# Six slots for expert weights, with the residual rows kept in DRAM while the experts run

### What is the reference?

```python
def _layer(...):                       # D_MODEL 1024, 32 experts of width 256, two of them for each token
    ...
    x = x + g1 * (merged @ w_o)        # the residual rows, "x1" in the kernel
    h2 = _rmsnorm(x, n2) * (1 + sc2) + sh2
    x = x + g2 * _apply_moe(h2, ...)
    ...

def _moe(h, w_rg, b_rg, w_re, b_re, w1, w3, w2):
    ...
    a = jnp.einsum('td,edf->tef', h, w1)
    b = jnp.einsum('td,edf->tef', h, w3)
    hid = jax.nn.silu(a) * b * comb.astype(h.dtype)[:, :, None]
    return jnp.einsum('tef,efd->td', hid, w2)

y_prompt = _rmsnorm(xp, final_g)
```

### What was edited?

x1 is no longer kept in SBUF. A ring of two buffers of 1024 columns takes the rows, each tile is stored to `x1_dram` when its sum is made, and all nine tiles are loaded back behind the twenty-eighth `down`. The room goes to two more slots of weights; slots, scratch tiles and the tables of the final sum are laid out anew, the loads of the final sum's tables are issued at the end of the experts, and the loops over experts take six at a time. The first expert's weights are issued in three pieces from tile 0 of the projection on.

```diff
+        x1_dram = nc.dram_tensor("x1_dram", [TA, D], F32, kind="Internal").ap()
-            _, D_e0, D_e1, D_e2, _, D_e3, _ = pieces("G", (8256, 6144, 6144, 6144, 9216, 6144, 5160), same, F32)
+            _, D_e1, D_e2, D_e3, D_e0, D_e4, D_e5, _ = pieces("G", (8256,) + (6144,) * 6 + (2088,), same, F32)
-        x1 = R2[:, 0:9 * D].rearrange("p (t c) -> p t c", t=9)
+        x1n = [M[:, 32832 + j * D:32832 + (j + 1) * D] for j in range(2)]
+        x1 = M[:, 14400:14400 + 9 * D].rearrange("p (t c) -> p t c", t=9)
-        we = [D_e0, D_e1, D_e2, D_e3]
+        we = [D_e0, D_e1, D_e2, D_e3, D_e4, D_e5]
...
+            def x1_rows(t, slot, rows=P):
+                sp.wait_ge(s["x1_r"], t + 1)
+                sp.dma_start(x1_dram[bass.ds(t * P, rows), :], x1n[slot][0:rows]).then_inc(s[X1_SEM[slot]], 16)
-            def next_rows(t):
+            def next_rows(t, slot):
                 sp.wait_ge(s["x1_r"], t + 1)
                 sp.dma_start(xt, A["x"][bass.ds(t + 1, 1)].rearrange("o p c -> (o p) c")).then_inc(s["xr_in"], 16)
+                x1_rows(t, slot)
                 out_rows(t)
...
-            with sp.Fori(0, 6) as t:
-                next_rows(t)
+            next_rows(0, 0)
+            weights13(0, 0, 0)
+            next_rows(1, 1)
+            weights13(0, 0, 1)
+            next_rows(2, 0)
+            weights2(0, 0)
+            next_rows(3, 1)
+            next_rows(4, 0)
+            next_rows(5, 1)
             sp.wait_ge(s["m_c"], 5)
             sp.wait_ge(s["m_lo"], 6)
-            weights(0, 0)
-            weights2(0, 0)
-            with sp.Fori(6, NT) as t:
-                next_rows(t)
-            sp.wait_ge(s["wo_mm"], NT + 1)
             weights(1, 1)
             weights2(1, 1)
+            next_rows(6, 0)
+            next_rows(7, 1)
+            sp.wait_ge(s["wo_mm"], NT + 1)
+            weights(2, 2)
+            weights2(2, 2)
+            x1_rows(NT, 0, NS)
             out_rows(NT, NS)
-            weights(2, 2)
             weights(3, 3)
-            sp.wait_ge(s["lg_r"], NT + 1)
+            sp.wait_ge(s[X1_SEM[0]], X1_AT[0] + 16 * (NT // 2 + 1))
+            sp.wait_ge(s[X1_SEM[1]], X1_AT[1] + 16 * (NT // 2))
+            weights(4, 4)
+            weights2(4, 4)
+            sp.wait_ge(s["route_mm"], RM["slots1"])
             weights2(3, 3)
-            sp.wait_ge(s["xg_in0"], 16)
-            weights2(2, 2)
+            weights(5, 5)
+            weights2(5, 5)
 
             def refill(b, slot):
-                sp.wait_ge(s["u_done"], 2 * (b - 4) + 1)
+                sp.wait_ge(s["u_done"], 2 * (b - 6) + 1)
                 weights13(b, slot, 0)
-                sp.wait_ge(s["u_done"], 2 * (b - 4) + 2)
+                sp.wait_ge(s["u_done"], 2 * (b - 6) + 2)
                 weights13(b, slot, 1)
 
             def refill2(b, slot):
-                sp.wait_ge(s["s2"], b - 3)
+                sp.wait_ge(s["s2"], b - 5)
                 weights2(b, slot)
...
+            sp.wait_ge(s["s2"], 28)
+            for t in range(NT + 1):
+                r = P if t < NT else NS
+                sp.dma_start(x1[0:r, t, :], x1_dram[P * t:P * t + r, :]).then_inc(s["x_in3"], 16)
...
-            def resid(t, slot, rows=P):
+            def resid(t, slot, stored, rows=P, first=False):
                 dve.wait_ge(s["wo_mm"], t + 1)
-                xd = x1[0:rows, bass.ds(t, 1), :].rearrange("p o c -> p (o c)")
+                if not first:
+                    dve.wait_ge(s[X1_SEM[slot]], X1_AT[slot] + 16 * stored)
+                xd = x1n[slot][0:rows]
...
             hidden_out(NE - 1)
+            act.dma_start(FG, A["fg"].to_broadcast([P, D])).then_inc(s["tab_in"], 16)
+            table(G2, 5, P)
+            act.dma_start(G2s, mod_dram[1:9, 5 * D:6 * D]).then_inc(s["tab_in"], 16)
             rows_back(NE - 2, 0, 16 * (NE // 2 - 1))
...
             dve.wait_ge(s["tab_in"], 112 + 48)
+            dve.wait_ge(s["x_in3"], X1_BACK_AT + 16 * (NT + 1))
```

More of the change, by code:

```diff
@@ L125, in build @@
             B_lo, _, B_w, _, B_m, _, B_m0, _ = pieces("B", (8256, 8256, 8192, 11200, 3072, 1024, 1024, 6184), same)
-        C_x, C_w0, C_w1, C_w2, _, C_w3, _, C_h2, _ = pieces("C", (8256, 6144, 6144, 6144, 9216, 6144, 1024, 2048, 2088), ctx)
+        C_x, C_w1, C_w2, C_w3, C_w0, C_w4, C_w5, _ = pieces("C", (8256,) + (6144,) * 6 + (2088,), ctx)
         R0, R1, R2 = (M[:, a:b] for _, a, b in bounds)
@@ L288, in build @@
         slot_y = work[0:CAP, 2048:2048 + NE]
-        cnt, nbx = R0[:, 7816:7848], R0[:, 7848:7880]
+        CM = P + 1024
+        cnt, nbx = const[:, CM:CM + 32], const[:, CM + 32:CM + 64]
         SUM_PAD = NE // 2
-        sums = [R0[:, 7680 + (SUM_PAD + NE) * j:7680 + (SUM_PAD + NE) * (j + 1)] for j in range(2)]
+        sums = [const[:, CM + 64 + (SUM_PAD + NE) * j:CM + 64 + (SUM_PAD + NE) * (j + 1)] for j in range(2)]
         incl, free = sums[1][:, SUM_PAD:], sums[0][:, SUM_PAD:]
-        emap = R0[0:1, 7552:7552 + NOVER + 1]
+        emap = const[0:1, CM + 160:CM + 160 + NOVER + 1]
@@ L294, in build @@
+        RS = M[:, 26688:26688 + 16384]
         thr_t = work[:, D:D + NE * MAXOV].rearrange("p (e j) -> p e j", e=NE)
-        blk_t = R1[0:1, 13400:13400 + NOVER * NE].rearrange("p (b e) -> p b e", b=NOVER)
+        blk_t = RS[0:1, 13400:13400 + NOVER * NE].rearrange("p (b e) -> p b e", b=NOVER)
         N2 = 2 * (NT + 1)
-        pos, ge, adj = (R1[:, 6144 + 288 * j:6144 + 288 * (j + 1)].rearrange("p (t e) -> p t e", t=9) for j in range(3))
-        prod18 = R1[:, 7008:7008 + 576].rearrange("p (t j e) -> p t j e", t=9, j=2)
@@ L300, in build @@
-        pf, nblk18, place18 = (R1[:, 7600 + 32 * j:7600 + 32 * j + N2] for j in range(3))
+        pos, ge, adj = (RS[:, 6144 + 288 * j:6144 + 288 * (j + 1)].rearrange("p (t e) -> p t e", t=9) for j in range(3))
+        prod18 = RS[:, 7008:7008 + 576].rearrange("p (t j e) -> p t j e", t=9, j=2)
+        pf, nblk18, place18 = (RS[:, 7600 + 32 * j:7600 + 32 * j + N2] for j in range(3))
         def r1(n, k):
-            return R1[:, n:n + N2 * k].rearrange("p (t e) -> p t e", t=N2)
+            return RS[:, n:n + N2 * k].rearrange("p (t e) -> p t e", t=N2)
@@ L304, in build @@
         past, inblk, atplace, tokblk = r1(8192, NBLK + 1), r1(9216, NBLK), r1(10240, CAP), r1(12288, NBLK)
-        slot_yo = R1[0:CAP, 14080:14080 + NOVER]
-        we = [D_e0, D_e1, D_e2, D_e3]
-        we_lo = [C_w0, C_w1, C_w2, C_w3]
-        h13, h2w, h2e = C_x[:, 0:4096], C_h2[:, :], C_x[:, 0:2048]
+        slot_yo = RS[0:CAP, 14080:14080 + NOVER]
+        we = [D_e0, D_e1, D_e2, D_e3, D_e4, D_e5]
+        we_lo = [C_w0, C_w1, C_w2, C_w3, C_w4, C_w5]
+        h13, h2w, h2e = C_x[:, 0:4096], C_x[:, 6016:8064], C_x[:, 0:2048]
@@ L310, in build @@
         xT_hi = C_x[:, 4096:4096 + KD * CAP].rearrange("p (k t) -> p k t", k=KD)
         xT_lo = C_x[:, 4864:4864 + KD * CAP].rearrange("p (k t) -> p k t", k=KD)
-        hid, sgh = R0[0:CAP, 5632:5632 + DE], R0[0:CAP, 5888:5888 + DE]
-        hidT_hi = C_x[:, 6144:6144 + 2 * CAP].rearrange("p (f t) -> p f t", f=2)
-        hidT_lo = C_x[:, 6336:6336 + 2 * CAP].rearrange("p (f t) -> p f t", f=2)
+        hid, sgh = work[0:CAP, 2048:2048 + DE], work[0:CAP, 2048 + DE:2048 + 2 * DE]
+        hidT_hi = C_x[:, 5632:5632 + 2 * CAP].rearrange("p (f t) -> p f t", f=2)
@@ L315, in build @@
+        hidT_lo = C_x[:, 5824:5824 + 2 * CAP].rearrange("p (f t) -> p f t", f=2)
         xg = [hrow, const[:, P:P + D]]
@@ L322, in kcols @@
             return w[:, 0:4096].rearrange("p (w k f) -> p k w f", w=2, k=KD)[:, k]
-        G2, FG = G1, R0[:, 6528:6528 + D]
-        G2s = work[0:NS, 2 * D:3 * D]
-        yg = R1[:, :].rearrange("p (t j c) -> p t j c", t=NT + 1, j=2)
+        FG, G2, G2s = M[:, 42048:42048 + D], M[:, 43072:43072 + D], M[0:NS, 44096:44096 + D]
+        yg = M[:, 23616:23616 + 18 * D].rearrange("p (t j c) -> p t j c", t=NT + 1, j=2)
         yo = R0[:, 0:2 * D].rearrange("p (s c) -> p s c", s=2)
@@ L383, in end @@
                 self.base, self.n = 0, self.at + rounds * self.per
-        W13_IN = ("w13_in", "ada_in")
-        W13_AT = (0, (16 * ADA1, 16 * ADA1, 32 * ADA1, 64))
+        W13_SEM = (("w13_in0", "w13_in1", "w13_in2", "w13_in3", "lw_in0", "lw_in1"),
+                   ("ada_in0", "ada_in1", "ada_in2", "wo_in0", "wo_in1", "wo_in2"))
+        W13_AT = (0, 0, 0, 0, 24 * KD, 24 * KD), (16 * ADA1, 16 * ADA1, 32 * ADA1, 64, 32, 32)
+        W2_SEM = "w2_in0", "w2_in1", "w2_in2", "w2_in3", "wy_in0", "wy_in1"
+        W2_AT = 0, 0, 0, 0, 24 * KD, 24 * KD
+        X1_SEM, X1_AT = ("crow_in", "const_in"), (16, 48)
+        X1_BACK_AT = 64
         def w13_in(u, slot):
-            return s["wo_in0" if u and slot == 3 else f"{W13_IN[u]}{slot}"]
+            return s[W13_SEM[u][slot]]
         def w13_count(u, slot, n):
-            return 16 * n + (W13_AT[1][slot] if u else 0)
+            return 16 * n + W13_AT[u][slot]
         for n in ("const_in misc_in crow_in c_step ada_in0 ada_in1 ada_in2 ada_w "
```

(135 more changed lines are left out.)

### What did one profiled run look like?

The page is one execution under the profiler, slowest core; times in us unless marked ns, Lnnn a source line. Parts: engine busy times, 40 slices in busy tenths (PEclk is TensorE's granted clock), DMA queues, the critical chain, the costliest instruction groups (busy, mean ns, idle before and its releaser), DMA issues.

```text
span 1288.5 us, 18502 instructions
## 1 busy us (share of the span) xinstructions
PE 1194.7 (93%) x7009; PEld 954.0 (74%) x7009; DVE 810.9 (63%) x1438; ACT 572.0 (44%) x916; POOL 141.3 (11%) x166
## 2 busy tenths in 40 slices
PE   5899999999997999999999999996699999889966
PEld 3787677676775798999999998884477777666622
DVE  2837756666565445534444564557599999888837
ACT  6433433333234124323333431112388888777732
POOL 2100000000000000000000001100122222343111
PEclk9899999999997999999999999998699999999977
DMA  9622242222402213333435741246799999999664
GB/s 353 261 81 93 84 164 86 92 93 81 165 20 88 104 63 128 117 131 114 142 104 184 255 166 70 85 172 236 248 363 370 361 366 347 358 354 364 249 248 166
DMA packets 59570, 242.43 MB, mean 188 GB/s; under 512 B 8416, under 2 KB 17064, under 8 KB 48746
## 3 DMA queue, kind: packets, MB, share of 16 engines
q1 hardware_dynamic: 51090, 220.16, 47.5%
q0 software_dynamic: 7488, 18.16, 4.2%
q10 hardware_dynamic: 928, 3.28, 0.7%
HBM read 224.81 MB, written 24.72 MB: 194 GB/s over the span
## 4 chain that ended last, share of the span: by engine, by line
PE 77%; SPq 7%; DVE 6%; DMA 5%; issue 2%; ACT 2%; POOL 0%; POOLq 0%; DVEq 0%; ACTq 0%
PE p L1798 15%; PE p L2058 11%; PE p L2178 9%; PE p L2068 5%; PE psS L2099 4%; PE psS L2197 4%; PE p L1994 4%; SPq L560 4%; PE psS L2058 4%; SPq L552 3%; PE p L2099 3%; DMA G<-in_we 2%; PE psS L2068 2%; DMA M<-in_w_ada 1%; PE psS L1861 1%
## 5 line engine op out<-in xcount | busy, mean ns | idle before, releaser
L1798 PE MATMUL p<-A 128*128 128x512 f32 (+2 forms) x888 | 230.6, 402 | 2.6 <-ACT M L863 1.4
L2178 PE MATMUL p<-C 128*96 128x512 f32 x768 | 194.1, 405 | 13.4 <-DVE C L1679 13.4
L1798 PEld LDWEIGHTS p<-A 128*128 128x128 f32 (+1 forms) x888 | 147.4, 175 | 54.6 <-issue 11.4
L2178 PEld LDWEIGHTS p<-C 128*96 128x96 f32 x768 | 122.4, 165 | 69.5 <-issue 23.0
L1569 DVE TENSOR_TENSOR C<-G,C 128x2048 fp32r<-128x2048 f32 x64 | 146.1, 2282 | 21.4 <-ACT C L1013 21.4
L2058 PE MATMUL p<-A,B 128*128 128x384 f32 (+1 forms) x864 | 141.5, 322 | 3.1 <-DVE I L1360 3.1
L2058 PEld LDWEIGHTS p<-A,B 128*128 128x128 f32 x864 | 138.2, 190 | 3.3 <-issue 3.3
L1013 ACT CAST C<-G 128x2048 fp32r<-128x2048 f32 x62 | 118.8, 1917 | 18.1 <-DMA G<-in_we 12.5
L2197 PE MATMUL psS<-C 128*96 128x512 f32 x384 | 95.8, 398 | 2.0 <-DVE C L1691 2.0
L918 ACT CAST B<-F 128x2048 fp32r<-128x2048 f32 x24 | 45.8, 1910 | 88.7 <-DMA F<-in_lift 88.7
L1450 DVE TENSOR_TENSOR work<-p,work 128x384 f32<-128x384 f32 (+1 forms) x36 | 18.6, 516 | 101.7 <-PE psS L2068 54.9
(11 more groups left out here) (323 smaller groups left out, 2040.5 us busy)
## 6 DMA issues: line engine op xcount, KB each, us to landing
G<-in_we SPq DMA_DIRECT2D x96, 1024.0 KB, 22.3
F<-in_lift SPq DMA_DIRECT2D x24, 1024.0 KB, 4.9
M<-in_w_ada SPq DMA_DIRECT2D x8, 2048.0 KB, 8.0
M<-in_lift SPq DMA_DIRECT2D x24, 512.0 KB, 3.6
M<-in_x SPq DMA_DIRECT2D x17, 512.0 KB, 3.7
D<-in_w_qkv SPq DMA_DIRECT2D x4, 2048.0 KB, 8.3
M<-y_dram SPq DMA_DIRECT2D x8, 1024.0 KB, 11.8
M<-in_rope SPq DMA_DIRECT2D x36, 192.0 KB, 2.4
```

The costliest lines, as they stand in the source:

```text
L1798: last = mm(out, x[k][:, t0:t0 + rows], y(k), start=k == 0 and j == 0, stop=k == KD - 1 and j == 2)
L2178: last = mm(up_bank[slot % 2][0:CAP, :], x[:, k, :], kcols(w, k), start=k == 0 and j == 0, stop=k == KD - 1 and j == 2)
```

### What were the times without the change?

| what | value |
|---|---|
| time, median of 3 runs | 1290.88 us (1290.32 to 1292.68) |
| profiled execution | 1290.32 us, span 1288.5 us |
| busy share of the span, PE, DVE, ACT | 93%, 63%, 44% |
| moved by all DMA queues | 242.43 MB, mean 188 GB/s |
| raw weights of the experts, 96 DMAs of 1024 KB | median 22.3 us from issue to landing |
| last tile of the projection: its matmuls begin | 879.63 us |
| last matmul of the last `up` ends | 1223.66 us |
| last `down` ends | 1231.57 us |
| gather of the first combined rows lands | 1242.19 us |

### Did it help?

Change in run time: -0.53%.

The changed kernel takes 1283.45 us (median of 5 runs, 1282.54 to 1284.6) where the kernel before takes 1290.88 (5 runs, 1289.37 to 1295.68). The ratio is 0.9947, 95% interval 0.9927 to 0.9967: faster by 0.33% to 0.73%. The profiled execution of after took 1282.54 us, span 1280.6 us.

A forecast was written before the change was run, and what follows sets the result against it. DMA rate was taken to bound the later experts, TensorE those from expert 2 to 17. 1290.9 - 12.3 (TensorE's pace kept) + 3.3 (gather 3, tables 0.3) = 1281.9; predicted 1281.5 us, range 1277 to 1287.

The forecast's parts named there:

- DMA sets the pace of the last 14 experts: Expert 17 to 31: weight DMAs hold experts to 10.1 us each; at TensorE's 9.23 us expert 31 starts 12.3 us sooner.
- six places leave 14 us to spare: Expert loop: 26 experts loaded after 921 us at 10.2 us each end near 1186 us, 14 us before expert 31's need.
- moving expert 0's weights and storing x1 during the projection is free: Projection: expert 0's weights and 4.2 MB of x1 stores fit into idle DMA time, with DMA at 0.54; no cost added.
- the first gather would cost 3 us more behind 4 MB of weights: First gather before the experts: 4.45 us between nearly drained queues, now meeting 4 MB of weights; 3 us added.
- the tables moved to the end cost 0.3 us: End of the experts: loading the final sum's tables there adds perhaps 0.3 us.
- The sum: Whole kernel: 1290.9 - 12.3 + 3.3 = 1281.9 us.
- The rival, that stores and loads ahead of VectorE would cost 2 us per tile: Projection: one shared queue ahead of VectorE loses 2 us in each of eight tiles, 16 us, 1298 us; slower 0.06.

### Why was the prediction right in its direction, and which of its steps were off?

The main cause of the gain is the lead of the weights over TensorE. With all of the change in place but only four experts' weights in flight instead of six, the kernel took 1294.48 us, 11.0 us more than the changed kernel's 1283.45 and 3.8 more than the kernel before measured beside it (1290.64). The gain of some 7 us is thus 11 from the two further places, less what the rest of the change costs. By the traces, counted from the first matmul of the projection, it is 10.1 less 5.8.

Point by point:

- **That DMA sets the pace of the last 14 experts, and that TensorE's pace would be 12.3 us shorter from expert 2 to 31: right.** The stretch went from 280.1 to 267.9 us, 12.2 us less; PE was busy for 120 of 120 us between 1080 and 1200 us, at a DMA rate no higher than before. The Trainium skill, "DMA: Bandwidth & Descriptors", "Specifications", puts the limit of HBM for one core, half of what two cores share, at about 358 GB/s. The 357 and 348 GB/s of this stretch lie there; the 364 GB/s of the stretch from 940 to 1080 us lie a little above, so it is no sharp bound here.
- **That six places leave 14 us to spare: wrong, this is the step that failed.** It took all queued work as done by 921 us and then 10.2 us per expert without a gap, so the last weights would land near 1186 us. In the trace the full places left DMA at 0.68 from 920 to 940 us, since a place could be loaded again only once its expert's `up` was through. SyncE issued the last two parts of `up` weights at 1171.7 and 1173.0 us, and they landed 27.8 and 29.0 us after issue:

```profile
L565 SPq DMA_DIRECT2D G<-in_we x2: 498/882/1267, 1171.7 to 1173.0; - x2
...
DMA to landing us min/median/max: 27.8/28.4/29.0
```

  That is at 1199.5 and 1202.0 us. ScalarE's casts of them begin at

```profile
1200.90 1.92 ACT L1045 CAST C<-G 128x2048 fp32r<-128x2048 f32 x1
...
1204.86 1.93 ACT L1045 CAST C<-G 128x2048 fp32r<-128x2048 f32 x1
```

  so they were there 1.4 and 2.9 us ahead, not 14; the last `down` weights, issued at 1184.0 us, landed at 1207.9, 5.2 us ahead of their cast. From 921 us to 1202 us it is 10.8 us per expert for 26 experts, though the idle DMA time from 920 to 940 us is only some 6 us of the 16 by which 1186 was missed; what makes up the rest is open. With five experts in flight, which by the estimate should have done nearly as well, the stretch from expert 2 to expert 31 took 276.8 us, 8.9 more. That the error did not reach the predicted time was luck: six happened to be enough.
- **That moving expert 0's weights and storing x1 during the projection is free: right.** From the first matmul of the projection to the issue of the first gather it is 146.7 us in both traces, with DMA at 0.82 in place of 0.54 between 840 and 860 us. The load back of x1 was issued from 1188.4 to 1205.4 us and stands nowhere in the chain.
- **That the first gather would cost 3 us more behind 4 MB of weights: right in kind, too small in size.** It took 8.67 us instead of 4.45, and by expert 2's start 4.85 us were lost. The kernel before had held its last 1 MB of first weights until the gather had landed, and the change took that wait out. With the 4 MB held likewise, the gather took 4.22 us and the kernel 1280.17 us, 3.3 us less.
- **That the tables moved to the end cost 0.3 us: 0.6 us.** ScalarE issued them ahead of the copy that frees the last `down`'s banks; with SyncE issuing them the `down` began 0.6 us sooner after the last `up`.
- **Not foreseen: the last `down` at a low clock.** Its twelve matmuls took 4.55 us instead of 2.99. The windows over them (us; PE, PEld, DVE, ACT, POOL busy; clock, DMA share, GB/s) show a granted clock of 0.66 after,

```profile
1218.00:1223.00 5.00, 4.55 (x12) 2.74 (x12) 0.00 (x0) 0.27 (x2) 0.91 (x1) 0.66 0.73 243
```

  and of 1.00 before:

```profile
1228.50:1231.60 3.10, 2.99 (x12) 1.86 (x12) 0.00 (x0) 0.01 (x1) 0.91 (x1) 1.00 0.36 104
```

  This is 1.6 us given back. What sets it is open. It isn't the idle time just ahead alone: with the tables issued by SyncE TensorE sat idle for 1.97 us ahead of it, as in the kernel before (1.98), and the `down` still took 4.55.
- **The sum.** I had -12.3 + 3.3 = -9.0 us, which is 1281.9; the forecast of 1281.5 lay 0.4 below it without a reason. By the traces the changed part gives -12.2 (experts 2 to 31) + 4.9 (first gather to expert 2) + 2.1 (from expert 31 to the end of the last `down`) + 0.9 (behind it) = -4.3 us. Of the 0.9, 0.7 is the first store of `y` in the chain, 7.10 us instead of 6.39; why it took longer is open. Another 3.6 us came ahead of the projection, in a stage that the change does not touch and where the granted clock differed. With -4.3 us alone the time would have been 1286.6, at the edge of the range: that it came as near as 1283.45 may in part be luck. The timed runs, -7.4 us with an interval from 4.3 to 9.4, allow for both; how much of that 3.6 us their medians hold, one trace of each kernel can't say.
- **The rival, that stores and loads ahead of VectorE would cost 2 us per tile, did not happen:** the tiles came at the same pace, 13.8 us each in both traces.

### What carries over to other kernels?

Where each step needs a little more DMA time than engine time, a deeper prefetch doesn't raise the rate; it pays for the shortfall out of idle DMA time from before the loop, and it is worth its full price only if the loop ends before the lead is used up (five experts in flight gained 6 us of the 15 that six gained over four). Reckon that lead from the landing times of a trace, against the casts or matmuls that want them, not from bytes by rate: the 14 us of the estimate were 1. And look at what small transfer on the critical path now meets the prefetch: one wait that let a gather of a few microseconds go ahead of 4 MB of weights gave back nearly half as much again as the change had gained.

### What did the runs show of the hardware?

- **A prefetch's cost to a small DMA.** The first gather took 4.45 and 4.22 us where the weights were nearly drained or held back, 4.98 us with four experts in flight, 7.26 us with five, and 8.67 us (8.52 in a second kernel) beside 4 MB of weights; the median of all gathers stayed at 8.3 to 8.6 us in every kernel.
- **TensorE's clock after a pause.** The last `down`, behind 2.0 to 2.6 us of idle time, ran at full clock (2.99 us) in the kernel before and with four or five experts in flight, and took 4.55 us with six, in all three kernels that had them. In the first group TensorE had had stalls in the stretch from 1085 to 1200 us, in the second none. The Trainium skill, "TensorE: Matmul & The Clock Gate", section "What's actually happening", has two states, 1.2 and 2.4 GHz, set by how busy the array has been. The granted 0.66 as a mean of a `down` that took 1.5 times as long fits a part of it at the lower state; why six kernels fall into these two groups no run here shows.
- **The clock's noise in unchanged code.** The mean granted clock from 440 to 460 us was 0.83 in one trace and 1.00 in the other, and the start of the projection moved between 758.38 and 762.57 us over six traces. That is 4.2 us, over half of the effect under study, and a reason to measure from a landmark next to the change.
